# A transformer block's norm, made tile by tile inside the loop that produces its input

## The chip, the cores and the metric

## The reference

Two layers of a diffusion block over 256 context and 256 latent tokens of 1024 columns in float32. Cut to what matters here, a layer does this for its tokens (context and latent ones, each with its own modulation; in the last layer only the latent ones go on behind the mixers):

```python
hl = modulate(rms_norm(x, g_mix), mod[0], mod[1])
out = token_mixers(hl)                 # three branches; merge: (sum of gate * branch @ w) @ w_out
x = x + mod[2] * out
hl = modulate(rms_norm(x, g_ffn), mod[3], mod[4])
x = x + mod[5] * moe_ffn(hl)           # router, 8 of 64 experts per token, one shared expert

def rms_norm(x, g): return x * rsqrt(mean(x * x, -1) + EPS) * g
def modulate(h, shift, scale): return h * (1 + scale) + shift
```

## The kernel before

Tokens are tiled by 128: four tiles in layer 0 (`nt` is 4) and the two latent ones in layer 1 (`nt` is 2). X, the residual stream, stays in SBUF as token rows (`e.X[:, t]`, 128 tokens x 1024); `e.hT` holds the normed activations transposed, eight blocks `k` of 128 columns x 512 tokens.
The out-projection loop is the second block of `merge_stage`. TensorE first transposes the merged branches (`pieces`, L1471; ScalarE L1492 and VectorE L1502 split them into a high and a low part). Then it goes over `units`, ordered by column half j and then by tile t: units 0 to nt-1 make the first 512 columns of each tile, units nt to 2nt-1 the second. A unit is 24 products of 128x128 with 128x512, three for each of the eight blocks k (`products`, L330 and L332), and adds up in bank 4 + u % 4. ScalarE rounds the weights of the two halves (`split.round_high`, L352), VectorE leaves their low part (`leave_low`, L359). For each unit VectorE multiplies by the gate (L1512) and adds to X (L1516). In this block SyncE loads the gate's rows and the weights of the shared expert.

`norm_stage`, called with the tag "ffn" behind `end_part`, is one block over all tiles: VectorE makes the scale `e.Affn` (L548); it and ScalarE halve the tiles for the sums of squares (L552, L582); one Sqrt on ScalarE (L584); one reciprocal (L556) and one multiply that spreads the inverse root over diagonal matrices, one per tile (L558). TensorE multiplies each 128x128 piece of X with the diagonal, which transposes and scales it in one product (L574); VectorE (L524) and ScalarE (L526) take four blocks each out of PSUM with scale and shift into `e.hT`. The same function makes the norm ahead of the mixers, with the tag "mix". Its core for a tile:

```python
for k in range(KT):
    last = T.matmul(PS[:, 2 * i + k // 4, (k % 4) * P:(k % 4) * P + P], e.X[:, t, k * P:k * P + P], dg[:, i], start=True, stop=True)
```

The routing block (`shared_route_stage`) comes next. SyncE issues the router weights (L1649), a table (L1650) and eight pieces of expert weights (L1647). TensorE transposes a tile back to token form (L1744), makes the router products (L1824), the shared expert's gate-and-up products (L1750), ranks and positions; VectorE makes the choice of experts. Then follows `experts_stage`, which gathers token rows by DMA, transposes them (L1991) and multiplies with expert weights that stream in (L1956 issues them in the order that the routing found), and the sum of the results.

Of the kernel before, what the change touches and what calls it, by code (L numbers as in the profile page):

```python
# [18 lines left out]
P = 128  # L19
D, L = 1024, 2  # L20
KT = D // P
NCTX = NLAT = 256
NTOK = NCTX + NLAT
TT = NTOK // P
LAT0 = NCTX // P
# [67 lines left out]
class Plan:  # L93
# [5 lines left out]
    def __init__(self, l):  # L99
        fixed, groups = CLASSES[l]  # L100
        turns = sorted((x / times, g) for g, (group, times) in enumerate(groups) for x in range(times))
        order = [q for x, g in turns for q in groups[g][0]]
        many = [fixed] * FIXED + sorted(order, reverse=True)
        of = {q: [r for r in range(FIXED, NE) if many[r] == q] for q in set(order)}
        ranks = list(range(FIXED)) + [of[q].pop(0) for q in order]
        self.cap = [Q * q for q in many]
        self.where, self.ends = [0] * NE, {}
        self.blocks = [[] for b in range(sum(many) * Q // P)]
        self.quarters = []
        at = 0  # L110
        for r in ranks:
            self.where[r], end = at, at + self.cap[r]
            self.quarters += [(r, x) for x in range(0, self.cap[r], Q)]
            while at < end:
                slots = next(n for n in (P, P // 2, Q) if at % n == 0 and at + n <= end)
                self.blocks[at // P].append((r, at % P, slots, at - self.where[r]))
                self.ends[r] = at // P
                at += slots
        for b, parts in enumerate(self.blocks):
            if any(slots == Q for r, at, slots, first in parts):  # L120
                self.blocks[b] = [(r, at + x, Q, first + x) for r, at, slots, first in parts for x in range(0, slots, Q)]
        self.pieces = self.new_pieces(0, (0, 1))
        for b in range(len(self.blocks)):
            if b + 1 < len(self.blocks):
                self.pieces += self.new_pieces(b + 1, (0, 1))
            self.pieces += self.new_pieces(b, (2,))
        self.at = {x: i for i, x in enumerate(self.pieces)}
        self.prefetched = next(i for i, x in enumerate(self.pieces) if x[0] >= FIXED)
# [5 lines left out]
ALU = mybir.AluOpType  # L134
ACT = mybir.ActivationFunctionType
# [158 lines left out]
def layer(nc, a, e, l):  # L294
    need_ctx = l < L - 1
    tiles = list(range(TT)) if need_ctx else list(range(LAT0, TT))
    with ExitStack() as mix:

        e.hTh = e.sb(mix, f"hT_high{l}", [P, KT, NTOK], F32R)
        m = Space()  # L300
        m.aqT, m.aqT_r = e.sb_both(mix, f"aqT_{l}", [P, 4, NTOK])
        m.bqT, m.bqT_r = e.sb_both(mix, f"bqT_{l}", [P, 4, NTOK])
        m.cqT, m.cqT_r = e.sb_both(mix, f"cqT_{l}", [P, 4, NTOK])
        m.bkT = e.sb(mix, f"bkT_{l}", [P, 4, NTOK])
        m.ckT = e.sb(mix, f"ckT_{l}", [P, 4, NTOK])
        m.akT = e.sb(mix, f"akT_{l}", [P, 1, NTOK])
        m.misc = e.sb(mix, f"misc_{l}", [P, TT, 144])
        m.ck, m.ck_r = e.sb_both(mix, f"ck_{l}", [P, TT, 512])
        m.bv, m.bv_r = e.sb_both(mix, f"bv_{l}", [P, TT, 512])
        m.cv, m.cv_r = e.sb_both(mix, f"cv_{l}", [P, TT, 4, P + 1])  # L310
        if l == 0:
            e.fill = ModFill(nc, a, e)
            mod_stage(nc, a, e)
        norm_stage(nc, a, e, l, "mix", range(TT), e.Amix, 0)
        proj_stage(nc, a, e, m, l, tiles)
        attn_a_stage(nc, a, e, m, l, tiles)
        attn_b_stage(nc, a, e, m, l, tiles)
        mlstm_stage(nc, a, e, m, l, tiles)
        merge_stage(nc, a, e, m, l, tiles)
    e.end_part()  # L320
    norm_stage(nc, a, e, l, "ffn", tiles, e.Affn, 3)
    moe(nc, a, e, l, tiles)

# [1028 lines left out]
        sp.dma_start(dst[:, v], a["mod_rows"][l, v:v + 1, which * D:which * D + D].to_broadcast([P, D])).then_inc(done, 16)  # L1353

def merge_stage(nc, a, e, m, l, tiles):

    V, A, T, PS, sem = e.V, e.A, e.T, e.PS, e.sem
    nt = len(tiles)
# [6 lines left out]
    with ExitStack() as st, nc.Block() as block:  # L1366
# [10 lines left out]
        @block.sync  # L1377
        def _(sp):
            for c in range(6):
                e.sp_loads(sp, PLACE[l, "merge", c] + 1 + RING)  # L1380
                if l == 0 and c < 4:
                    rows = a["y_rows"].rearrange("(b p) d -> p b d", p=P)[:, c * ROWBLKS // 4:(c + 1) * ROWBLKS // 4]
                    sp.dma_start(rows, e.bc(e.cst[:, 0:D].unsqueeze(1), P, ROWBLKS // 4, D)).then_inc(e.s_rows_set, 16)
            e.sp_loads(sp, PLACE[l, "out", 0] + RING)
# [63 lines left out]
    with ExitStack() as st, nc.Block() as block:  # L1448
        s_yt, s_yh, s_ys, s_out, s_xu, s_om, s_rows = (sem(f"{n}{l}") for n in (
            "yT", "yT_high_stored", "yT_low_stored", "out_done", "x_updated", "out_gated", "mix_rows_loaded"))  # L1450
        YT = [m.aqT_r, m.bqT_r]
        rows = flat[:, 0:2 * D].rearrange("p (v d) -> p v d", v=2)
        og = e.sb(st, f"out_gated{l}", [P, 2, 512])
        split = Split(e, st, f"out{l}", [(PLACE[l, "out", j], [(k * 512, 512) for k in range(KT)]) for j in range(2)], KT)
        pieces = [(t, j) for t in tiles for j in range(2)]
        units = [(j, t) for j in range(2) for t in tiles]
        for j in range(2):
            e.freed[PLACE[l, "out", j]] = (s_out, nt * (j + 1))

        @block.sync  # L1460
        def _(sp):
            load_gate_rows(sp, a, l, 2, rows, s_rows)
            e.sp_loads(sp, PLACE[l, "shared", 0] + 1)

        @block.tensor
        def _(pe):
            for i, (t, j) in enumerate(pieces):
                if i >= 4:
                    pe.wait_ge(s_ys, i - 3)
                for k in range(4):  # L1470
                    last = T.transpose(PS[:, i % 4, k * P:k * P + P], YY[j][:, t, k * P:k * P + P], e.ident)  # L1471
                last.then_inc(s_yt, 1)
            for u, (j, t) in enumerate(units):
                toks = slice(t * P, t * P + P)
                if j == 0:
                    pe.wait_ge(s_ys, 2 * (u + 1))
                if u >= 4:
                    pe.wait_ge(s_om, u - 3)
                for k in range(KT):
                    if u % nt == 0:  # L1480
                        split.wait(pe, j, k)
                    yt = (high[k // 4][:, k % 4, toks], YT[k // 4][:, k % 4, toks])
                    used, last = products(T, PS[:, 4 + u % 4, :], yt, split.block(j, k, 0, 512), k == 0, k == KT - 1)
                    if u % nt == nt - 1:
                        used.then_inc(split.s_used, 1)
                last.then_inc(s_out, 1)

        @block.scalar
        def _(act):
            for i, (t, j) in enumerate(pieces):  # L1490
                act.wait_ge(s_yt, i + 1)
                A.activation(high[j][:, :, t * P:t * P + P], PS[:, i % 4, :].rearrange("p (k q) -> p k q", k=4),  # L1492
                             ACT.Copy).then_inc(s_yh, 1)
                if i == 1:
                    split.round_high(act, 0)
            split.round_high(act, 1)

        @block.vector
        def _(dve):
            for i, (t, j) in enumerate(pieces):  # L1500
                dve.wait_ge(s_yh, i + 1)
                V.tensor_tensor(YT[j][:, :, t * P:t * P + P], PS[:, i % 4, :].rearrange("p (k q) -> p k q", k=4),  # L1502
                                high[j][:, :, t * P:t * P + P].bitcast(F32), ALU.subtract).then_inc(s_ys, 1)
                if i == 1:
                    split.leave_low(dve, 0)
            dve.wait_ge(s_rows, 32)
            for u, (j, t) in enumerate(units):
                if u == nt - 1:
                    split.leave_low(dve, 1)
                v = 0 if t < LAT0 else 1  # L1510
                dve.wait_ge(s_out, u + 1)
                V.tensor_tensor(og[:, u % 2], PS[:, 4 + u % 4, :], rows[:, v, j * 512:j * 512 + 512],  # L1512
                                ALU.mult).then_inc(s_om, 1)
                dve.wait_ge(s_om, u + 1)
                xs = e.X[:, t, j * 512:j * 512 + 512]
                V.tensor_tensor(xs, xs, og[:, u % 2], ALU.add).then_inc(s_xu, 1)  # L1516

def moe(nc, a, e, l, tiles):
# [988 lines left out]
```

## Time and profile before

| | us |
|---|---|
| median of 3 runs | 2858.04 |
| lowest, highest | 2855.96, 2858.28 |
| the profiled execution | 2855.76 |
| its span, first to last instruction | 2853.9 |
| TensorE busy (share of the span) | 2244.1 (79%) |
| VectorE busy | 1000.4 (35%) |
| ScalarE busy | 591.2 (21%) |
| mean granted clock of TensorE | 0.884 |

The span is that of the profiled execution. An engine's share of busy time is a mean over stages with different limits, so it does not say what a change in one stage is worth. The granted clock is a share of 2.4 GHz: 1.00 is that level, 0.50 is 1.2 GHz, and a stretch between the two had both.

### The profile page before, as it was taken

How to read it: one execution, taken by the hardware profiler on the slowest of the kernel's cores; microseconds unless marked ns; L12 is line 12 of the kernel's file. 1: busy time of each engine (PE TensorE's matmuls, PEld its weight loads, DVE VectorE, ACT ScalarE, POOL GpSimd, SP SyncE). 2: the span in 40 equal slices, each digit the busy share in tenths (PEclk: the TensorE clock that was granted, in tenths of full speed). 3: DMA queues.
4: the chain of work that ended last, by engine and by line, in shares of the span. 5: the costliest groups of instructions: out<-in, count | busy, mean ns of one | idle time of the engine just before them, and what ended most of it. 6: DMA issues, size and time to landing. Idle time of an engine off the chain costs nothing. (4 is left out here: it accounts for less than half of the span.)

```text
span 2853.9 us, 32251 instructions
## 1 busy us (share of the span) xinstructions
PE 2244.1 (79%) x11946; PEld 1350.8 (47%) x11946; DVE 1000.4 (35%) x1979; ACT 591.2 (21%) x1190; POOL 214.7 (8%) x204
## 2 busy tenths in 40 slices
PE   5998886679997889998989159975698696777761
PEld 3886544468875444333333058854486332222220
DVE  3412554753433432111111562255664331111114
ACT  2323342033322111111111032233253110000000
POOL 0000000000000111111111500000000010111002
PEclk7999996889998889999999679976799898888995
DMA  5212562026614179999999632200143699999994
GB/s 231 89 46 103 192 233 94 30 89 250 251 74 175 45 274 401 420 419 418 412 409 401 218 136 75 94 39 0 45 162 133 262 358 420 420 418 417 415 381 151
DMA packets 102254, 656.48 MB, mean 230 GB/s; under 512 B 17552, under 2 KB 17552, under 8 KB 45136
## 3 DMA queue, kind: packets, MB, share of 16 engines
q1 hardware_dynamic: 74160, 578.85, 50.4%
q0 software_dynamic: 27936, 75.54, 7.0%
q8 instruction: 97, 1.59, 0.2%
q14 instruction: 61, 0.50, 0.1%
HBM read 614.96 MB, written 65.57 MB: 238 GB/s over the span
## 5 line engine op out<-in xcount | busy, mean ns | idle before, releaser
L2004 PE MATMUL banks<-weights,gatheredT 128*32 128x512 f32 (+2 forms) x3000 | 535.4, 633 | 97.9 <-DMA weights<-in_wexp 87.8
L2004 PEld LDWEIGHTS banks<-weights,gatheredT 128*32 128x32 f32 (+2 forms) x3000 | 173.4, 127 | 435.3 <-issue 432.3
L2027 PE MATMUL banks<-weights,actT 128*32 128x512 f32 (+2 forms) x1144 | 252.0, 644 | 46.1 <-DMA weights<-in_wexp 28.5
L2099 DVE COPY actT<-banks 128x256 f32<-128x256 f32 x73 | 31.0, 424 | 607.6 <-PE banks L2014 607.6
L332 PE MATMUL banks<-weights_r,hT_high 128*128 128x512 f32 (+1 forms) x592 | 229.6, 388 | 0.0
L2061 ACT ACTIVATE silu<-banks 128x256 f32<-128x256 f32 x73 | 28.1, 385 | 613.4 <-PE banks L2004 613.4
L2027 PEld LDWEIGHTS banks<-weights,actT 128*32 128x32 f32 (+2 forms) x1144 | 73.8, 130 | 152.4 <-issue 150.4
L2106 DVE COPY hT<-banks 128x512 f32<-128x512 f32 x73 | 50.5, 691 | 265.4 <-PE banks L2027 265.2
L1978 POOL DMA_INDIRECT y_rows<-hT,slot_row x73 | 73.7, 1009 | 927.2 <-DVE hT L2106 907.8
L330 PE MATMUL banks<-hT_high,weights_high_in 128*128 128x512 f32 (+1 forms) x336 | 127.4, 379 | 15.0 <-DVE weights_r L359 15.0
L1909 POOL TENSOR_TENSOR weights<-weights 128x256 f32<-128x256 f32 x6 | 10.4, 1726 | 1582.7 <-ACT weights L1877 1582.7
L2027 PE MATMUL banks<-more_weights,actT 128*32 128x512 f32 (+2 forms) x448 | 114.6, 647 | 16.2 <-DMA weights<-in_wexp 11.4
L359 DVE TENSOR_TENSOR weights_r<-weights,weights_high_in 128x512 fp32r<-128x512 f32 (+1 forms) x128 | 79.5, 658 | 135.4 <-ACT weights_high_in L352 135.4
L332 PEld LDWEIGHTS banks<-weights_r,hT_high 128*128 128x128 f32 x592 | 113.8, 192 | 21.7
L332 PE MATMUL banks<-hT_r,weights_high_in 128*128 128x512 f32 (+1 forms) x336 | 122.9, 366 | 0.0
L332 PE MATMUL banks<-hT_high,weights_r 128*128 128x512 f32 (+1 forms) x336 | 122.8, 366 | 0.0
L330 PE MATMUL banks<-weights_high_merge,hT_high 128*128 128x512 f32 x288 | 113.9, 396 | 4.9 <-DVE weights_r L359 4.9
L332 PE MATMUL banks<-weights_high_merge,hT_r 128*128 128x512 f32 x288 | 116.0, 403 | 0.0
L2068 ACT ACTIVATE hT<-banks 128x512 f32<-128x512 f32 x73 | 43.6, 597 | 302.4 <-PE banks L2027 302.4
L1991 PE MATMUL banks<-constants,hT 128*128 128x128 f32 x584 | 79.4, 281 | 24.3 <-DMA hT<-h_rows,slot_token 24.3
L359 DVE TENSOR_TENSOR weights_r<-weights,weights_high_merge 128x512 fp32r<-128x512 f32 x144 | 92.7, 687 | 8.1 <-ACT weights_high_merge L352 8.0
L352 ACT ACTIVATE weights_high_merge<-weights 128x512 fp32r<-128x512 f32 x144 | 85.1, 626 | 45.3 <-PE banks L332 16.2
(407 smaller groups left out, 3655.5 us busy)
## 6 DMA issues: line engine op xcount, KB each, us to landing
weights<-in_wexp SPq DMA_DIRECT2D x328, 1024.0 KB, 27.7
weights<-in_wseq SPq DMA_DIRECT2D x44, 2048.0 KB
more_weights<-in_wexp SPq DMA_DIRECT2D x56, 1024.0 KB, 27.4
weights<-in_wseq SPq DMA_DIRECT2D x14, 3072.0 KB
y_rows<-constants SPq DMA_DIRECT2D x4, 5632.0 KB, 25.1
h_rows<-weights SPq DMA_DIRECT2D x6, 512.0 KB, 3.0
weights<-in_wseq SPq DMA_DIRECT2D x2, 1088.0 KB
x_resident<-in_x SPq DMA_DIRECT2D x1, 2048.0 KB, 18.4
```

Source lines behind the costliest of these rows:

```text
L330: T.matmul(out, lh, rh, start=start, stop=False)
L332: return T.matmul(out, *second, start=False, stop=False), T.matmul(out, *third, start=False, stop=stop)
L352: self.e.A.activation(self.high[:, b, 0:width], w[:, at:at + width], ACT.Copy).then_inc(self.s_high, 1)
L359: self.e.V.tensor_tensor(self.e.ring_low[n % RING][:, at:at + width], w[:, at:at + width], self.high[:, b, 0:width].bitcast(F32), ALU.subt ...
L1978: G.indirect_dma_start(a["y_rows"], bass.IndirectOffsetOnAxis(ap=r.yidx[:, n:n + 1], axis=0), b.y[:, n % 2], None, bounds_check=nb * P - 1 ...
L1991: last = T.transpose(PS[:, k // 4, (k % 4) * P:(k % 4) * P + P], b.xg[:, p, k * P:k * P + P], e.ident)
L2004: last = T.matmul(PS[at:at + many, 2 + p, :], b.xT[:, p, 4 * c + k, at:at + many], weights(rank, c, k), start=c == k == 0, stop=c == 1 and ...
L2027: last = T.matmul(PS[at:at + many, 4 + j, :], b.acT[:, p, k, at:at + many], weights(rank, 2, 2 * k + j), start=k == 0, stop=k == 1)
L2061: A.activation(b.sl[:, p], PS[:, 2 + p, 0:DE], ACT.Silu).then_inc(s_sl, 1)
L2068: A.activation(b.y[:, p, 0:512], PS[:, 4, :], ACT.Copy).then_inc(s_ye, 1)
L2099: V.tensor_copy(b.acT[:, p].rearrange("p k t -> p (k t)"), PS[:, 6, 0:2 * P]).then_inc(s_at, 1)
L2106: V.tensor_copy(b.y[:, p, 512:D], PS[:, 5, :]).then_inc(s_ye, 1)
```

## The change

`norm_stage` is no longer called behind merge. Its work for the experts is done by a new class, `TileNorm`, for one tile at a time in the engine programs of the out-projection loop. As soon as both halves of a tile's X are written (a unit with j = 1), ScalarE squares and sums that tile and takes the Sqrt, VectorE takes the reciprocal and makes the tile's diagonal, and TensorE multiplies the tile with it behind the next unit's products; the two engines store the result into `e.hT` one unit later still. All sums of squares are ScalarE's now. PSUM banks 0 to 3, free behind the first transposes, alternate by tile. Squares, sums and diagonals lie in buffers of the mixers that are no longer read. Six semaphores come with the class, and the eight of the norm stage go.

```diff
--- before.py
+++ after.py
@@ -318,7 +318,6 @@
         mlstm_stage(nc, a, e, m, l, tiles)
         merge_stage(nc, a, e, m, l, tiles)
     e.end_part()
-    norm_stage(nc, a, e, l, "ffn", tiles, e.Affn, 3)
     moe(nc, a, e, l, tiles)
 
 
@@ -1353,6 +1352,59 @@
         sp.dma_start(dst[:, v], a["mod_rows"][l, v:v + 1, which * D:which * D + D].to_broadcast([P, D])).then_inc(done, 16)
 
 
+class TileNorm:
+
+
+    def __init__(self, e, l, tag, tiles, scale, shift, squares, ms, dg):
+        self.e, self.l, self.tiles, self.scale, self.shift = e, l, tiles, scale, shift
+        self.squares, self.ms, self.dg = squares, ms, dg
+        self.s_sc, self.s_rs, self.s_dg, self.s_tp, self.s_va, self.s_vb = (e.sem(f"{x}_{tag}{l}") for x in (
+            "scale_ready", "inv_rms", "inv_rms_diag_ready", "transposed", "evac_dve", "evac_act"))
+
+    def scales(self, g):
+        e = self.e
+        e.V.scalar_tensor_tensor(self.scale[:], e.modc[:, self.l, self.shift + 1], 1.0, e.bc(g.unsqueeze(2), P, KT, 2),
+                                 ALU.add, ALU.mult).then_inc(self.s_sc, 1)
+
+    def rms(self, act, i):
+        e, ms = self.e, self.ms[:, i:i + 1]
+        e.alink(e.A.activation(self.squares, e.X[:, self.tiles[i]], ACT.Square, accum_out=ms))
+        e.A.activation(ms, ms, ACT.Sqrt, bias=e.eps, scale=1.0 / D).then_inc(self.s_rs, 1)
+
+    def inverse(self, dve, i):
+        e, ms = self.e, self.ms[:, i:i + 1]
+        dve.wait_ge(self.s_rs, i + 1)
+        e.vlink(e.V.reciprocal(ms, ms))
+        e.V.tensor_scalar(self.dg[:, i], e.ident, ms, None, ALU.mult).then_inc(self.s_dg, 1)
+
+    def bank(self, i, k):
+        return self.e.PS[:, 2 * (i % 2) + k // 4, (k % 4) * P:(k % 4) * P + P]
+
+    def transposes(self, pe, i):
+        e = self.e
+        pe.wait_ge(self.s_dg, i + 1)
+        if i >= 2:
+            pe.wait_ge(self.s_va, i - 1)
+            pe.wait_ge(self.s_vb, i - 1)
+        for k in range(KT):
+            last = e.T.matmul(self.bank(i, k), e.X[:, self.tiles[i], k * P:k * P + P], self.dg[:, i], start=True, stop=True)
+        last.then_inc(self.s_tp, 1)
+
+    def store(self, eng, i, on_dve):
+        e, t = self.e, self.tiles[i]
+        v = 0 if t < LAT0 else 1
+        eng.wait_ge(self.s_sc, 1)
+        eng.wait_ge(self.s_tp, i + 1)
+        for k in range(0, 4) if on_dve else range(4, KT):
+            dst = e.hT[:, k, t * P:t * P + P]
+            sc, sh = self.scale[:, k, v:v + 1], e.modc[:, self.l, self.shift, k, v:v + 1]
+            if on_dve:
+                last = e.V.tensor_scalar(dst, self.bank(i, k), sc, sh, ALU.mult, ALU.add)
+            else:
+                last = e.A.activation(dst, self.bank(i, k), ACT.Identity, bias=sh, scale=sc)
+        last.then_inc(self.s_va if on_dve else self.s_vb, 1)
+
+
 def merge_stage(nc, a, e, m, l, tiles):
 
     V, A, T, PS, sem = e.V, e.A, e.T, e.PS, e.sem
@@ -1452,6 +1504,8 @@
         rows = flat[:, 0:2 * D].rearrange("p (v d) -> p v d", v=2)
         og = e.sb(st, f"out_gated{l}", [P, 2, 512])
         split = Split(e, st, f"out{l}", [(PLACE[l, "out", j], [(k * 512, 512) for k in range(KT)]) for j in range(2)], KT)
+        norm = TileNorm(e, l, "ffn", tiles, e.Affn, 3, m.cqT[:, 0:2].rearrange("p j q -> p (j q)"), m.akT[:, 0, 0:nt],
+                        m.cqT[:, 2].rearrange("p (t q) -> p t q", t=TT))
         pieces = [(t, j) for t in tiles for j in range(2)]
         units = [(j, t) for j in range(2) for t in tiles]
         for j in range(2):
@@ -1484,6 +1538,11 @@
                     if u % nt == nt - 1:
                         used.then_inc(split.s_used, 1)
                 last.then_inc(s_out, 1)
+                if u > nt:
+                    if u == nt + 1:
+                        pe.wait_ge(s_ys, 2 * nt)
+                    norm.transposes(pe, u - nt - 1)
+            norm.transposes(pe, nt - 1)
 
         @block.scalar
         def _(act):
@@ -1494,9 +1553,16 @@
                 if i == 1:
                     split.round_high(act, 0)
             split.round_high(act, 1)
+            for i in range(nt):
+                act.wait_ge(s_xu, nt + i + 1)
+                norm.rms(act, i)
+                if i:
+                    norm.store(act, i - 1, False)
+            norm.store(act, nt - 1, False)
 
         @block.vector
         def _(dve):
+            norm.scales(e.colp[:, l, KT:2 * KT])
             for i, (t, j) in enumerate(pieces):
                 dve.wait_ge(s_yh, i + 1)
                 V.tensor_tensor(YT[j][:, :, t * P:t * P + P], PS[:, i % 4, :].rearrange("p (k q) -> p k q", k=4),
@@ -1514,6 +1580,11 @@
                 dve.wait_ge(s_om, u + 1)
                 xs = e.X[:, t, j * 512:j * 512 + 512]
                 V.tensor_tensor(xs, xs, og[:, u % 2], ALU.add).then_inc(s_xu, 1)
+                if j == 1:
+                    norm.inverse(dve, u - nt)
+                    if u > nt:
+                        norm.store(dve, u - nt - 1, True)
+            norm.store(dve, nt - 1, True)
 
 
 def moe(nc, a, e, l, tiles):
```

## Rows read from the trace of the kernel before

**Rows 1.** The page, the span in 40 slices: DMA busy in tenths, and GB/s.
```profile
...
DMA  5212562026614179999999632200143699999994
GB/s 231 89 46 103 192 233 94 30 89 250 251 74 175 45 274 401 420 419 418 412 409 401 218 136 75 94 39 0 45 162 133 262 358 420 420 418 417 415 381 151
```

**Rows 2.** The DMA view of layer 0, 866 to 902 us.
```profile
...
DMA packets 2, 0.02 MB, mean 1 GB/s; under 512 B 0, under 2 KB 0, under 8 KB 0
```

**Rows 3.** Timeline of VectorE (DVE), layer 0: start, us, engine, line, operation, [idle before <-releaser].
```profile
...
860.92 0.69 DVE L1512 TENSOR_TENSOR out_gated<-banks,cv 128x512 f32<-128x512 f32 x1 [3.15 <-PE banks L332]
...
877.72 0.69 DVE L1512 TENSOR_TENSOR out_gated<-banks,cv 128x512 f32<-128x512 f32 x1 [4.18 <-PE banks L332]
878.45 0.69 DVE L1516 TENSOR_TENSOR x_resident<-x_resident,out_gated 128x512 f32<-128x512 f32 x1
885.41 0.17 DVE L548 SCALAR_TENSOR_TENSOR a_ffn<-mod_cols,col_params 128x16 f32<-128x16 f32 x1 [6.27 <-PEq L240]
...
889.90 0.18 DVE L556 RECIPROCAL ms_ffn<-ms_ffn 128x4 f32<-128x4 f32 x1 [1.78 <-ACT ms_ffn L584]
890.11 0.69 DVE L558 TENSOR_TENSOR inv_rms_diag_ffn<-constants,ms_ffn 128x512 f32<-128x512 f32 x1
```

**Rows 4.** Timeline of ScalarE (ACT), layer 0.
```profile
...
885.62 1.06 ACT L582 ACTIVATE squares_ffn<-x_resident 128x1024 f32<-128x1024 f32 x1 [29.90 <-DVE a_ffn L548]
886.58 0.19 ACT L582 ACTIVATION_READ_ACCUMULATOR squares_ffn<-x_resident 128x1 f32 x1
...
888.20 1.28 ACT L584 ACT_TABLE_LOAD   x1 [0.25 <-DVE ms_ffn L552]
889.50 0.30 ACT L584 ACTIVATE ms_ffn<-ms_ffn,epsilon 128x4 f32<-128x4 f32 x1
...
900.88 1.50 ACT L526 ACTIVATE hT<-banks,mod_cols,a_ffn 128x128 f32<-128x128 f32 x4 [0.28 <-PE banks L574]
```

**Rows 5.** Timeline of SyncE (SP), then of TensorE (PE), layer 0.
```profile
...
902.66 0.33 SPq L1649 DMA_DIRECT2D weights<-in_wr  x1
...
890.86 9.99 PE L574 MATMUL banks<-inv_rms_diag_ffn,x_resident 128*128 128x128 f32 x64 [13.17 <-DVE inv_rms_diag_ffn L558]
902.70 1.07 PE L1744 MATMUL banks<-constants,hT 128*128 128x128 f32 x8 [1.85 <-PEq L508]
905.39 7.08 PE L1824 MATMUL banks<-hT,weights 128*64 128x512 f32 x16 [1.62 <-DMA weights<-in_wr]
```

**Rows 6.** Timeline of VectorE, SyncE, then TensorE, layer 1.
```profile
...
2195.01 0.69 DVE L1512 TENSOR_TENSOR out_gated<-banks,cv 128x512 f32<-128x512 f32 x1 [4.12 <-PE banks L332]
...
2201.80 0.18 DVE L548 SCALAR_TENSOR_TENSOR a_ffn<-mod_cols,col_params 128x16 f32<-128x16 f32 x1 [5.37 <-PEq L240]
...
2213.58 0.33 SPq L1649 DMA_DIRECT2D weights<-in_wr  x1
...
2205.70 6.08 PE L574 MATMUL banks<-inv_rms_diag_ffn,x_resident 128*128 128x128 f32 x32 [10.72 <-DVE inv_rms_diag_ffn L558]
...
2216.24 3.67 PE L1824 MATMUL banks<-hT,weights 128*64 128x256 f32 x16 [1.55 <-DMA weights<-in_wr]
```

**Rows 7.** Windows: us, each engine's busy time (instructions), granted clock (PEclk), DMA share, GB/s.
```profile
...
838.00:877.70 39.70, 39.69 (x171) 31.63 (x169) 14.85 (x22) 5.06 (x8) 0.00 (x0) 1.00 0.20 80
877.70:890.80 13.10, 0.00 (x0) 0.00 (x0) 4.89 (x9) 3.88 (x6) 0.00 (x0) 0.69 0.00 1
890.86:894.68 3.82, 3.82 (x18) 3.82 (x19) 0.00 (x0) 0.00 (x0) 0.00 (x0) 0.50 0.02 4
897.31:899.10 1.79, 1.79 (x18) 1.79 (x17) 1.37 (x5) 1.51 (x5) 0.00 (x0) 1.00 0.00 0
922.20:940.00 17.80, 16.42 (x70) 11.59 (x70) 6.28 (x29) 3.09 (x7) 0.00 (x0) 0.71 0.39 154
2272.00:2280.00 8.00, 8.00 (x60) 3.16 (x64) 0.69 (x1) 0.60 (x1) 1.36 (x2) 0.80 0.47 127
```

**Rows 8.** Timeline of TensorE, the start of layer 1's expert stage.
```profile
...
2268.31 1.97 PE L1991 MATMUL banks<-constants,hT 128*128 128x128 f32 x8 [9.69 <-DMA hT<-h_rows,slot_token]
```

## The prediction

> **What bounds the kernel now.** I began with the page's forty slices [rows 1]: two long stretches, one per layer, have the DMA engines at 9 tenths and 400 to 420 GB/s; these are the expert stages, which run at the rate at which weights arrive. Work taken out of them would gain little. The change lies ahead of them, in slices where DMA is low. So the next view asks whether anything is in flight there that keeps its own time: between 866 and 902 us the DMA moved 0.02 MB [rows 2]. The reader is to see that nothing there waits for a fixed arrival: merge, norm, routing and experts follow each other behind block ends, and a microsecond taken out ahead of the routing block moves the DMA-bound stretch behind it earlier whole.
>
> Then the timeline of that stretch. In layer 0 the last out product is done when VectorE starts its gating at 877.72; the last update of X ends at 879.14, and VectorE's first instruction of the norm stage starts 6.27 us later, at 885.41 [rows 3]. In that gap no engine computes: it holds the block's end, SyncE's clearing of the part's semaphores one by one, and the next block's start. The norm ends with ScalarE's evictions at 902.38 [rows 4], and SyncE issues the router weights, its first instruction of the routing block, at 902.66 [rows 5]; so a block end without the clearing costs about 0.3 us. From mark to mark, 877.72 to 902.66, layer 0 spends 24.94 us; layer 1, 2195.01 to 2213.58, spends 18.57 [rows 6]. All of it is on the path.
>
> **What goes, what comes.** Both stretches go, except what must still follow the last out product. I rebuild that for the last tile from the same rows; T is the moment at which VectorE can start the last gating.
>
> Gate and add on VectorE, 1.42 (877.72 to 879.14). To ScalarE 0.04 (VectorE ends at 885.58, the Square starts at 885.62). Square of 1024 columns with its accumulator read, 885.62 to 886.77, 1.15. Another 0.04 to start the Sqrt, an estimate by the same hand-over, and 0.30 for it. To VectorE 0.10 (889.80 to 889.90); reciprocal to the next start, 0.21 [rows 3, 4]. The diagonal is now one tile's, 128 columns by a tensor_scalar. No row has that; it lies between the 0.17 of the shortest VectorE row and the 0.69 of the 512-column multiply that it replaces [rows 3]; I take 0.25, nearer the lower end, since it has a quarter of the columns. To PE 0.06 (890.80 to 890.86, [rows 5]). Together T + 3.57. Then the tile's eight transposing products at full clock, 1.79, as the third tile's window [rows 7], and four evictions on each of two engines, the longer 1.50 [rows 4]. The stage ends at T + 6.86.
>
> The other tiles' transposes go into PE's stream. In layer 0 they come after unit 5, after unit 6 and after unit 7; two stand ahead of the last unit's products, and since PE is busy throughout that loop [rows 7] nothing hides them: T moves by 2 x 1.79 = 3.58. The third falls into the wait for the last diagonal, T to T + 3.57: free. In layer 1, with two tiles, none precedes the last unit and T stays.
>
> Do the waits in the loop cost? PE's transposes after unit 5 need tile 0's diagonal. Unit 4 is done at 860.92 and units end 5.60 apart (three in the 16.80 us to 877.72, [rows 3]), so unit 5 ends at 866.52. The chain for tile 0 is the 3.57 from above with a table load of 1.28 [rows 4] in it: 865.8. The margin is 0.7 us; what the chain exceeds it by would be lost once per layer. What queues behind VectorE's wait for the Sqrt is the next gating, due at 866.52 as well. For later tiles a unit takes 5.60 + 1.79 = 7.4 us, while VectorE needs 3.6 and an eviction on top: no wait.
>
> SyncE is passed by nothing: in the norm block it only waited. The moved steps issue no DMA. The scale's 0.17 us on VectorE moves to the start of the out-projection block, where VectorE waits for transposes: free, 0.17 without that cover. Six semaphores join the part cleared behind the merge, eight leave the one cleared behind the experts. Layer 0's first part has seven more than layer 1's, and the gaps are 6.27 and 5.37 us [rows 3, 6], so at most 0.13 each; two fewer per layer gain 0 to 0.3; I take 0.
>
> Layer 0: 3.58 + 6.86 + 6.27 = 16.71 instead of 24.94, 8.23 less. Layer 1: 6.86 + 5.37 = 12.23 instead of 18.57, 6.34 less. Together 14.57 us.
>
> **What is given back: the clock.** The granted clock, 1.00 in the out loop, averages 0.69 over the idle 877.7 to 890.8; the first tile behind it runs at 0.50, the 1.2 GHz level, in 3.82 us, the third at 1.00 in 1.79 [rows 7]. So it is the norm's transposes that today pay for the return to 2.4 GHz: 9.99 - 4 x 1.79 = 2.83 us in layer 0 [rows 5], 6.08 - 2 x 1.79 = 2.50 in layer 1 [rows 6]. The routing block behind them starts at full speed; its eight transposes took 1.07 us after a pause of 1.85 [rows 5]. Those 2.83 and 2.50 are part of the stretches removed. But now PE pauses for the evictions, the clearing and the start, 1.50 + 6.27 + 0.3 = 8.1 us (7.2 in layer 1), and then meets the routing block. I take it as starting at 0.50. Its transposes then take 1.97, as the gather's do after a pause of 9.69 [rows 8]; they stay inside the 2.7 us until the router weights land, so that is free. The router products behind them, 7.08 and 3.67 us at full clock [rows 5, 6], are on the path and pay: nothing if the clock stays up, at most the 2.83 and 2.50 that the norm paid. Nearest is the gather's start, which also has transposes, a short wait and then long products: it lost 8 x (1 - 0.80) = 1.6 [rows 7]. I take 2.2, between it and the norm: 4.4 for both layers.
>
> The Trainium skill (TensorE: Matmul & The Clock Gate, "What's actually happening") makes the throttled state the default, which activity releases. It speaks against this change, for the removed transposes were that activity; the trace agrees, with 0.50 on the first tile.
>
> Sum: 14.57 - 4.4 = 10.2 us less. The profiled execution took 2855.76 us (span 2853.9), 2.3 below the median of 2858.04. Taken off its own time that is 2845.6, off the median 2847.8. I forecast 2848.
>
> **Rivals.** *The clock does not fall* in the shorter pause: the 4.4 us stay, 2843.5. For it: the mean of 0.69 says that part of today's pause ran at 1.00. Against: the new pause is only a third shorter.
>
> *Table loads in the tail.* Today the Squares come ahead of the one table load for Sqrt [rows 4]; now a Square follows a Sqrt. If the two don't share a table, both reload for the last tile, 2 x 1.28 per layer, 5.1 in all: 2853. For it: no row shows a Square behind a Sqrt. Against: the evictions follow the Sqrt with no load, and the Square followed the merge's Sigmoid with none.
>
> The skill (ScalarE: Activation LUTs, "What ACT_TABLE_LOAD costs") adds a drain to the load, some 2.66 us per switch; by it this rival would cost 10.6 and leave 2858. The trace differs: the Sqrt started 1.30 us after its load did.
>
> *Swallowed in the routing.* From 922 to 940 us the granted clock is 0.71, with PE busy 16.42 us [rows 7]. If the new start moves that to 0.50, it costs 16.42 x (0.71/0.50 - 1) = 6.9, and at most as much in layer 1: 13.8, up to 2862; with half of it 2855, no change that shows. For it: small products there are on the path. Against: some 7 us of long products lie in between.
>
> *Slower.* The clock stays at half through the router products and the first gate-and-up products (16 of the router's shape in either layer, so some 7.1 us each at full clock): 7.08 + 7.1 + 3.67 + 7.1 = 25 us lost in place of 4.4, 2868. It decides from 7.3 us lost per layer. Against: the norm's products, lighter than these, were back at 1.00 within two tiles.
>
> **Numbers.** Forecast 0.60 (own range 2845 to 2851), clock stays up 0.10, table loads 0.08, swallowed 0.16, slower 0.06. A difference of 0.2%, 5.7 us, is about what a measurement of this kernel can tell. Faster by more: the first two and a little of the third and fourth, 0.72; within: 0.21; slower: 0.07. The range 2842 to 2856 takes in the clock that stays up, the table loads and half of the swallowing.
>
> **What would show it.** No idle of PE in the out loop, 1.8 us per tile of transposes there; 6.9 us from the last gating's start to the last eviction; the same gap of about 6 us behind it; one table load ahead of the first Sqrt and none in the tail; layer 0's router products at about 9.3 us instead of 7.08; the routing block 8.2 and 6.3 us nearer to the merge's end; expert stages of unchanged length. A second table load, PE waiting for tile 0's diagonal, or products still at 0.50 behind the router's would prove me wrong.

## The result, and the profile after

The changed kernel takes 2838.1 us (median of 22 runs, 2819.39 to 2856.54), the kernel before 2853.84 us in 22 runs beside it (2838.89 to 2861.73). The ratio is 0.9946, 95% interval 0.9929 to 0.9962: 15.4 us less, between 10.8 and 20.3. Three more sets gave 0.9933 (0.9910 to 0.9956), 0.9929 (0.9905 to 0.9952) and 0.9943 (0.9922 to 0.9965). The forecast was 10.2 us less and a time of 2848 within 2842 to 2856. The direction came true; the time lies below the range, 9.9 us under the forecast. The three runs shown ahead lay within 2.4 us of each other, while 22 scatter over more than 20 us around a median that is 4.2 us lower; the other 5 to 6 us are the subject of the experiments.

First the tail. VectorE's timeline in layer 0 after the change, against [rows 3]:

```profile
861.40 0.69 DVE L1578 TENSOR_TENSOR out_gated<-banks,cv 128x512 f32<-128x512 f32 x1 [3.09 <-PE banks L331]
...
865.65 0.16 DVE L1377 RECIPROCAL akT<-akT 128x1 f32<-128x1 f32 x1 [2.83 <-ACT akT L1372]
865.85 0.29 DVE L1378 TENSOR_SCALAR cqT<-constants,akT 128x128 f32<-128x128 f32 x1
866.95 0.69 DVE L1578 TENSOR_TENSOR out_gated<-banks,cv 128x512 f32<-128x512 f32 x1 [0.81 <-PE banks L331]
...
874.29 0.69 DVE L1578 TENSOR_TENSOR out_gated<-banks,cv 128x512 f32<-128x512 f32 x1 [2.62 <-PE banks L331]
...
881.64 0.69 DVE L1578 TENSOR_TENSOR out_gated<-banks,cv 128x512 f32<-128x512 f32 x1 [2.62 <-PE banks L331]
882.37 0.69 DVE L1582 TENSOR_TENSOR x_resident<-x_resident,out_gated 128x512 f32<-128x512 f32 x1
884.60 0.16 DVE L1377 RECIPROCAL akT<-akT 128x1 f32<-128x1 f32 x1 [1.54 <-ACT akT L1372]
884.80 0.29 DVE L1378 TENSOR_SCALAR cqT<-constants,akT 128x128 f32<-128x128 f32 x1
```

Tile 0's diagonal is done at 866.14, 0.81 us ahead of the end of unit 5 at 866.95: the margin, forecast at 0.7 us, held. Units then come 7.35 us apart, 5.60 and 1.75 of transposes. ScalarE (against [rows 4]) loads one table ahead of the first Sqrt and none in the tail:

```profile
864.02 1.28 ACT L1372 ACT_TABLE_LOAD   x1
865.32 0.30 ACT L1372 ACTIVATE akT<-akT,epsilon 128x1 f32<-128x1 f32 x1
...
883.09 1.06 ACT L1371 ACTIVATE cqT<-x_resident 128x1024 f32<-128x1024 f32 x1 [4.47 <-DVE x_resident L1582]
884.06 0.19 ACT L1371 ACTIVATION_READ_ACCUMULATOR cqT<-x_resident 128x1 f32 x1
884.27 0.29 ACT L1372 ACTIVATE akT<-akT,epsilon 128x1 f32<-128x1 f32 x1
...
887.29 1.50 ACT L1404 ACTIVATE hT<-banks,mod_cols,a_ffn 128x128 f32<-128x128 f32 x4 [1.33 <-PE banks L1390]
```

From the last gating to the last eviction's end: 881.64 to 888.79, 7.15 us. SyncE's first issue of the routing, then TensorE up to the second gate-and-up products, layer 0 (against [rows 5]):

```profile
895.27 0.33 SPq L1720 DMA_DIRECT2D weights<-in_wr  x1
```
```profile
885.14 2.05 PE L1390 MATMUL banks<-cqT,x_resident 128*128 128x128 f32 x16 [1.75 <-DVE cqT L1378]
895.31 1.94 PE L1815 MATMUL banks<-constants,hT 128*128 128x128 f32 x8 [8.12 <-PEq L240]
897.93 9.84 PE L1895 MATMUL banks<-hT,weights 128*64 128x512 f32 x16 [0.68 <-DMA weights<-in_wr]
...
917.53 0.44 PE L1828 MATMUL banks<-constants,weights 128*128 128x128 f32 x2 [1.55 <-POOL weights L1980]
917.96 2.44 PE L1845 MATMUL banks<-expert_mask,constants 128*128 128x64 f32 x20
920.24 1.06 PE L1848 MATMUL banks<-expert_mask,constants 128*128 128x64 f32 x8
921.22 0.63 PE L1850 MATMUL banks<-constants,expert_mask 128*64 128x1 f32 x8
921.78 3.70 PE L1838 MATMUL banks<-weights,weights 128*128 128x512 f32 x8
...
930.49 0.92 PE L1821 MATMUL banks<-weights,hT 128*128 128x512 f32 x1 [1.41 <-DVE expert_order L1792]
```

The pause is the forecast's 8.1 us, the transposes behind it are slow (from here on a cold start; with the clock still up it is a warm one), and the router products take 9.84 instead of 7.08: 2.76 lost. In layer 1 (against [rows 6]), by the timelines of SyncE and TensorE, the issue is 12.79 us behind the last gating (2185.20) instead of 18.57, and 1.65 are lost:

```profile
2197.99 0.33 SPq L1720 DMA_DIRECT2D weights<-in_wr  x1
```
```profile
2200.61 5.32 PE L1895 MATMUL banks<-hT,weights 128*64 128x256 f32 x16 [0.64 <-DMA weights<-in_wr]
```

Windows of this kernel (columns as in [rows 7]) give the clock: dropped in the pause, 0.50 behind it, mixed in the router products, and then 1.00 where the kernel before had 0.71:

```profile
887.20:895.30 8.10, 0.00 (x0) 0.02 (x1) 1.36 (x4) 1.50 (x4) 0.00 (x0) 0.66 0.00 1
895.30:897.90 2.60, 1.94 (x8) 1.55 (x8) 0.00 (x0) 0.00 (x0) 0.00 (x0) 0.50 0.59 188
897.93:907.80 9.87, 9.84 (x16) 2.76 (x16) 0.59 (x2) 0.00 (x0) 0.00 (x0) 0.72 0.99 390
917.50:930.50 13.00, 11.56 (x71) 8.26 (x71) 6.32 (x30) 3.10 (x7) 0.00 (x0) 1.00 0.31 122
2200.60:2206.00 5.40, 5.32 (x16) 2.86 (x16) 0.59 (x2) 0.03 (x1) 0.00 (x0) 0.69 0.94 333
```

That last reading is the surprise. The work from the transposes L1828 to the second gate-and-up products, "the middle" from here on, took 12.96 us (917.53 to 930.49); in the kernel before, from 922.23 to 940.06, 17.83:

```profile
922.23 0.44 PE L1757 MATMUL banks<-constants,weights 128*128 128x128 f32 x2 [1.55 <-POOL weights L1909]
...
940.06 1.52 PE L1750 MATMUL banks<-weights,hT 128*128 128x512 f32 x2 [1.41 <-DVE expert_order L1721]
```

So the 2.76 lost in layer 0's router products came back, and 2 us more. In layer 1 nothing came back: the same stretch, again from the transposes of the shared expert's first product to the second gate-and-up products, takes 10.40 us in this profile and 10.32 in that of the kernel before.

### The profile page after: what moved, and what is told of

It is laid out like the page before. It is cut to its first block and busy times, and to the rows that moved or that the text cites. A ratio compares the mean times of both kernels' runs of the same rounds, so it can differ in the third digit from the quotient of the medians.

```text
span 2840.2 us, 32248 instructions
## 1 busy us (share of the span) xinstructions
PE 2235.4 (79%) x11946; PEld 1348.3 (47%) x11946; DVE 997.9 (35%) x1981; ACT 595.8 (21%) x1200; POOL 216.5 (8%) x204
```

## The experiments

Every profile is read by the same marks, which are starts of rows in microseconds behind the gating of the second half's first tile (860.92 in [rows 3], 861.40 above). Issue is that of the router weights; router runs from the router products to the transposes ahead of the sigmoid; experts is the first transposes of gathered tokens.

```
                    layer 0                           layer 1           experts
                    issue  router  middle  experts    issue   experts   0 + 1
before              41.74    7.76   17.83   148.30    24.11     78.84   227.14
before_again        41.64    7.76   17.83   150.62    24.10     78.87   229.49
before_third        41.16    7.76   17.82   147.59    24.13     78.75   226.34
after               33.87   10.52   12.96   137.37    18.34     74.80   212.17
after_again         33.92    8.93   17.83   143.82    18.34     75.31   219.13
after_third         33.86   10.67   12.95   137.48    18.33     74.78   212.26
after_fourth        33.87   10.59   12.96   138.33    18.33     74.97   213.30
layer0_only         33.85   10.56   12.96   138.25    24.10     82.22   220.47
layer1_only         41.80    7.76   17.83   150.46    18.35     75.95   226.41
warm                35.21    7.76   17.82   141.61    19.58     74.70   216.31
warm_mid            33.86    7.76   17.84   142.60    18.92     72.74   215.34
warm_short          33.86    9.87   16.17   142.68    18.33     75.10   217.78
norm_twice          49.27    9.12   17.83   160.62    28.06     85.22   245.84
before_early_clear  36.15    9.45   16.15   144.02    20.00     75.54   219.56
early_clear         29.30    9.37   17.85   136.96    14.10     71.39   208.35
early_clear_again   29.30    9.62   16.17   137.31    14.09     71.62   208.93
early_warm          29.55    7.77   16.17   135.80    15.69     74.47   210.27
```

**The two kernels again.** Edit: none.

> The kernel before, unchanged, for a second profile. In the first one the middle of layer 0's routing (from the transposes of the shared expert's first product to the second gate-and-up products) took 17.83 us at a low clock; in the changed kernel's profile the same work took 12.96 us. Theory chance: the clock there falls or not by where the stretch happens to lie, in either kernel; then 17.83 need not come again, and the time is the same as before. Theory start: a routing block that starts warm, right behind the norm's transposes, always meets it; then 17.8 us within 0.3 comes again. Layer 1's same stretch: 10.3 us in both.

> The changed kernel, unchanged, for a second profile and more times. Both theories: 10 to 20 us faster than before; router products 9.3 to 9.9 us in layer 0 and 5.0 to 5.6 us in layer 1, as they start at half clock; the routing block's first issue 7.9 and 5.8 us nearer to the merge's end. Theory chance: the middle of layer 0's routing takes anything from 13 to 18 us. Theory start: 13.0 us within 0.3, as in the first profile.

Before_again gave a ratio of 1.0005 (0.9988 to 1.0022); router and middle are what they were. After_again gave 0.9933, and its middle took 17.83, not 12.96. TensorE's timeline of it, the same rows as above:

```profile
915.95 0.44 PE L1828 MATMUL banks<-constants,weights 128*128 128x128 f32 x2 [1.55 <-POOL weights L1980]
916.37 3.62 PE L1845 MATMUL banks<-expert_mask,constants 128*128 128x64 f32 x20
919.79 1.91 PE L1848 MATMUL banks<-expert_mask,constants 128*128 128x64 f32 x8
921.63 1.01 PE L1850 MATMUL banks<-constants,expert_mask 128*64 128x1 f32 x8
922.57 6.20 PE L1838 MATMUL banks<-weights,weights 128*128 128x512 f32 x8
...
933.78 0.70 PE L1821 MATMUL banks<-weights,hT 128*128 128x512 f32 x1 [1.41 <-DVE expert_order L1792]
```

The 4.87 us are in the products: 3.62 for 2.44, 1.91 for 1.06, 1.01 for 0.63, 6.20 for 3.70. Its window has 0.71 where the first profile had 1.00:

```profile
915.95:933.80 17.85, 16.44 (x71) 11.51 (x71) 6.30 (x30) 3.09 (x7) 0.00 (x0) 0.71 0.32 129
```

So theory start, always 13.0 us, falls. But chance in either kernel is not what the table shows: the kernel before has 17.8 each time, the changed one 13.0 three times out of four.

> The changed kernel, unchanged, once more, beside the two warm kernels on the same chip. 0.993 to 0.9955 against before. Router products and the middle of the routing in layer 0 together: 23.5 us or 26.8 us, the two values that cold starts have shown, and not the 25.6 us of every warm start.

> The kernel before, unchanged, once more. Same as before within 3 us; the router products at 7.76 us up to the sigmoid's transposes and the middle of layer 0's routing at 17.8 us, 25.6 together, as in each of the warm starts so far.

After_third gave 0.9929, before_third 1.0012 (0.9993 to 1.0030). Router and middle add up to 25.6 in each profile of before, and in the changed kernel to 23.5, 26.8, 23.6 and, in after_fourth, 23.6.

**One layer at a time.** Edit, for layer 0 (for layer 1 the other way round); the loop's new calls have the same condition:

```diff
     e.end_part()
+    if l != 0:
+        norm_stage(nc, a, e, l, "ffn", tiles, e.Affn, 3)
     moe(nc, a, e, l, tiles)
```

> The change in layer 0 alone; layer 1 keeps its norm stage. By the sum of the prediction, layer 0's share is 6 us; by the first pair of profiles 10.9 us up to the experts' first transposes, of which 4.9 are the middle of the routing at a higher clock. Theory chance: over many runs about 6 to 8 us less, 0.9975. Theory start (a cold start spares the middle of the routing): 10 to 11 us less, 0.996. In the profile layer 1 is as before: 24.1 us from the gating of the second half's first tile to the router weights' issue.

> The change in layer 1 alone; layer 0 keeps its norm stage. Forecast for layer 1: 6.3 us less up to the routing, 2.2 given back by the clock, 4.1 in all; the first pair of profiles has 5.8, 1.6 and 4.1. Both theories: 4 us less, 0.9986. Theory start: layer 0's middle of the routing takes 17.8 us as in the kernel before; theory chance: 13 to 18.

Timed, layer 0 alone gave 0.9990 (0.9963 to 1.0017), layer 1 alone 0.9973 (0.9950 to 0.9995). The first interval only just reaches the 10.6 us that its profile shows in layer 0 against the mean of before, and that profile's layer 1, whose code is that of the kernel before, lost 3.4 us: its middle took 11.98 us at a granted clock of 0.72, where the profile of before has 10.32 at 0.84, and the way from there to the experts 30.2 instead of 28.5. At this scatter the sets do not divide the gain by layer. By the marks layer 1 alone gives 2.9 us (forecast 4.1) and layer 0 alone 10.6 (forecast 6).

**The added part by itself.** Edit: the old stage called as well.

```diff
     e.end_part()
+    norm_stage(nc, a, e, l, "ffn", tiles, e.Affn, 3)
     moe(nc, a, e, l, tiles)
```

> The changed kernel with the old norm stage called behind merge as well, so that the norm is made twice with the same result. It prices the added part alone, with the removed part put back. My theory: against the kernel before, the two transposes in layer 0's loop cost 3.9 us and the tail behind the last update of X 5.6 us in each layer, together 15 us more, 1.005; the router products take 7.1 and 3.7 us, as behind the norm's transposes TensorE is warm. Rival, that the loop's additions are hidden by other work and only the removed stage counts: same as before within 3 us.

The ratio is 1.0046 (1.0025 to 1.0066), 13 us more, so the additions are not hidden. The issue is 7.8 and 3.9 us later than before, not the 9.5 and 5.6 that my expectation implies. Its router stretch in layer 0 was slow (9.12), against my expectation, and that without the long pause:

```profile
901.22 1.07 PE L1816 MATMUL banks<-constants,hT 128*128 128x128 f32 x8 [1.85 <-PEq L508]
904.95 8.45 PE L1896 MATMUL banks<-hT,weights 128*64 128x512 f32 x16 [2.65 <-DMA weights<-in_wr]
```

The routing's transposes stand 1.85 us behind those of the old norm, as in the kernel before, and take 1.07 at a granted clock of 1.00; only then did the clock fall, to 0.84 on average over the router products. In layer 1 these took 5.35 instead of 3.67.

**A warm start.** Edit (24 and 20 products; in warm_short 17 and 13, in warm_mid 20 and 17); SyncE's clearing runs beside it:

```diff
-        def end_part():
+        def end_part(busy=0):
             with nc.Block() as block:
+                if busy:
+                    @block.tensor
+                    def _(pe):
+                        for i in range(busy):
+                            T.matmul(PS[:, 7, 0:P], X[:, TT - 1, (i % KT) * P:(i % KT) * P + P], ident, start=True, stop=True)
...
-    e.end_part()
+    e.end_part(24 if l == 0 else 20)
     moe(nc, a, e, l, tiles)
```

> The changed kernel with TensorE kept busy by idle products of X with the identity while SyncE clears semaphores behind merge (24 products in layer 0, 20 in layer 1); the computation is the same. My theory, that the pause drops the clock and the router products pay for it: they take 7.1 and 3.7 us again, 2.7 and 1.6 us less than in the changed kernel, the gap stays at 6.5 us, and up to the end of the router products 4.4 us are gained. Rival, that the products are slow for another reason (the earlier expert weight stream, or cold code): 9.8 and 5.3 us as in the changed kernel. For the middle of the routing: if a warm start is what leads to the low clock there, layer 0's stretch goes back to 17.8 us and eats the gain; if it is chance, anything from 13 to 18.

The ratio is 0.9960 (0.9939 to 0.9980). The router products are back at full speed (7.76 to the sigmoid's transposes), so in the changed kernel their loss comes from the idle gap, as forecast; norm_twice shows that they can be slow without it. The issue is 1.3 us later in each layer, since the products outlasted the clearing, and the middle is 17.82. Beside after_again it was slower, 2843.16 against 2835.85.

> As the warm kernel, with fewer products of X with the identity (17 in layer 0, 13 in layer 1), as the first ones outlasted the clearing and held the routing back by 1.3 us. Both theories: the router weights are issued as early as in the changed kernel (33.9 and 18.3 us behind the gating of the second half's first tile), and the router products take 7.1 and 3.7 us. Theory price (as predicted: a cold start costs what the router products lose): 4.4 us faster than the changed kernel in timed runs, about 0.992 against before. Theory evens out (what a cold start loses in layer 0's router products it wins back on average in the middle of the routing, which a warm start has always met at 17.8 us so far): within 2 us of the changed kernel, and the middle of layer 0's routing at 17.8 us.

> As the warm kernel with 20 and 17 products, to end with the clearing. The router weights are issued at 33.9 to 34.3 and 18.3 to 18.8 us behind the gating of the second half's first tile, as in the changed kernel, and the router products take 7.1 to 8 and 3.7 to 4.5 us. Theory price: 3 to 4.4 us faster than the changed kernel beside it. Theory evens out: as fast as the changed kernel within 3 us, or slower, as the middle of layer 0's routing takes 16 to 18 us behind a warm start.

Warm_short, 0.9943 (0.9923 to 0.9964), did not stay warm: its router stretch took 9.87. Warm_mid did, with the changed kernel's issue in layer 0 and 0.6 us later in layer 1. TensorE's timeline, layer 0:

```profile
875.18 4.70 PE L245 MATMUL banks<-constants,x_resident 128*128 128x128 f32 x40 [1.91 <-PEq L1506]
881.39 1.07 PE L1821 MATMUL banks<-constants,hT 128*128 128x128 f32 x8 [1.50 <-PEq L240]
883.95 7.08 PE L1901 MATMUL banks<-hT,weights 128*64 128x512 f32 x16 [1.48 <-DMA weights<-in_wr]
```
```profile
901.21 3.57 PE L1851 MATMUL banks<-expert_mask,constants 128*128 128x64 f32 x20
...
907.36 6.25 PE L1844 MATMUL banks<-weights,weights 128*128 128x512 f32 x8
```

> The changed kernel, unchanged, on the same chip as the two others. 0.993 to 0.995 against before. Up to the experts' first transposes 137 to 144 us in layer 0 and 75 us in layer 1, counted from the gating of the second half's first tile.

Warm_mid gave 0.9941 (0.9918 to 0.9964), after_fourth beside it 0.9943 (0.9922 to 0.9965). Taking the cold start away gained nothing that can be measured. In layer 0 the 2.8 us of the router products were lost again in the middle (17.84 for 12.96). Layer 1 kept its gain: the middle took 8.70 us instead of 10.40, and the experts come after 72.74 instead of 74.8 to 75.3. Theory price would have had 3 to 4.4 us less; the timed sets, with intervals of 12 to 13 us, do not exclude that, but up to the experts warm_mid took 215.34 us over both layers, against 214.22 for the mean of the changed kernel.

**The gap itself.** Edit (in the kernel before likewise; the semaphores are released behind the stage):

```diff
+    old = list(e.part_sems)
     with ExitStack() as st, nc.Block() as block:
...
             load_gate_rows(sp, a, l, 2, rows, s_rows)
+            for s in old:
+                sp.sem_clear(s)
             e.sp_loads(sp, PLACE[l, "shared", 0] + 1)
```

> The kernel before with the same early clearing. My theory: the gap behind merge shrinks from 6.27 and 5.37 to 1.5 us, 4.5 us less per layer, some 9 us in all, 0.997; the norm's first transposes still start at half clock, since TensorE still waits for the sums of squares, 7 us in all. Rival: the gap stays, same as before.

> The changed kernel with early clearing, once more, beside the changed kernel. By the gap alone 8.8 us faster than it; with the cold starts of both alike, 6 to 9 us less in timed runs, about 0.990 to 0.991 against before. Rival, that the freed time is lost again in the routing: within 3 us of the changed kernel.

> The early clearing together with six products of X with the identity in the short rest of the gap. Structure alone: the routing starts 8.9 us earlier than in the changed kernel over both layers, some 22 us ahead of before, 0.992. Theory price: the router products take 7.1 and 3.7 us, another 4 us, 0.9905 to 0.991. Theory evens out: no more than the early clearing gave, 0.992, with the middle of layer 0's routing at 17.8 us.

The gap is the clearing: in early_clear the last eviction ends at 888.31 (886.81 and 1.50) and the issue follows 1.91 us behind, by the timelines of ScalarE and SyncE,

```profile
886.81 1.50 ACT L1407 ACTIVATE hT<-banks,mod_cols,a_ffn 128x128 f32<-128x128 f32 x4 [1.33 <-PE banks L1393]
```
```profile
890.22 0.33 SPq L1728 DMA_DIRECT2D weights<-in_wr  x1
```

where it was 6.48 behind 888.79. The issue is 4.6 and 4.2 us earlier than in the changed kernel. Before_early_clear gave 0.9956 (0.9931 to 0.9981), 12.5 us, where 9 were expected and its interval holds them; it too met slow router products in layer 0 (8.78 us) 1.85 us behind the old norm's transposes, with the routing's transposes between them at full speed (1.07). Early_clear gave 0.9930 twice (0.9898 to 0.9961; 0.9904 to 0.9957); early_warm 0.9921 (0.9892 to 0.9949). Beside after_fourth, early_clear_again had a median of 2835.33 against 2833.86. So the 8.8 us do not show as 8.8: router and middle took 27.2 and 25.8 us instead of mostly 23.5, and up to the experts 5 to 6 us are left against the mean of the changed kernel (208.35 and 208.93 against 214.22). No version is shown to beat it in time. Early_clear also missed an expectation: its pause on TensorE is 3.55 us, and the clock was low behind it all the same,

```profile
890.26 1.94 PE L1823 MATMUL banks<-constants,hT 128*128 128x128 f32 x8 [3.55 <-PEq L240]
```

with 1.94 us for the transposes that took 1.07 behind warm_mid's pause of 1.50. Nor did early_warm keep it in layer 1: behind pauses of 1.91 and 0.30 us the routing's transposes took 1.64 and the router products 5.35 instead of 3.67.

## Why the prediction was wrong

*What bounds it, and that a gain ahead of the routing passes on.* Right: in the profiles the experts start 13.4 us sooner on average over both layers (227.66 over three of before, 214.22 over four of after). The timed 15.4 has this inside its interval; what lies between is below the scatter and stays open.

*Removed and added work.* Right, within 1 us. Two transposes ahead of the last unit moved it by 3.4 to 3.7 (forecast 3.58); tail 7.15 (6.86; the last transposes, which stand alone, took 2.05 instead of 1.79); gap 6.48 (6.27). At the issue of the router weights 7.87 and 5.77 us are gained; forecast 8.23 and 6.34. The margin, the one table load and the free third transposes came as forecast. The rival of the table loads did not happen.

*What is given back: the clock.* This is the step that failed. Its size for the router products was right in the first profile, 2.76 + 1.65 = 4.41 against 4.4, and 2.8 to 4.6 over all four; so was the cause, as warm and warm_mid show. Wrong was to book it as a loss of the whole: "I take 2.2 ... 4.4 for both layers" ended at the router products. In layer 0 the middle of the routing ran at 1.00 instead of 0.71 in three of four profiles of the changed kernel (and in layer0_only), 4.87 us less; from the router products to the second gate-and-up products a cold start took 32.6 us against 34.7 of before, and 35.8 where the middle stayed slow. I had this stretch as the rival "swallowed", and only as a further loss from 0.71 to 0.50; the opposite move, from 0.71 to 1.00, was in the same row and had no chance. Warm_mid shows the balance in layer 0: with the loss taken away, the gain is gone as well. As means of the table's profiles, 13.4 us are gained at the issue (forecast 14.57), 4.0 go in the router stretches of both layers, 3.7 come back in layer 0's middle, and 0.3 in the rest, 13.4 up to the experts; the forecast had 10.2 because it had nothing for the 3.7.

The premise beside it, that the old norm's transposes hand the routing a clock at full speed, holds in the three profiles of before and not in norm_twice and before_early_clear, which lost 1.4 and 1.7 us in layer 0's router products behind the same 1.85 us pause. So the long pause came with the loss in every profile of the changed kernel, but is not needed for it.

The Trainium skill says of such starts that their length differs from run to run (TensorE: Matmul & The Clock Gate, "What's actually happening"). The trace agrees: the same router products took 8.25 to 9.98 us in four profiles of the changed kernel.

*The rivals.* "Clock does not fall" and "slower" did not come; the clock fell and rose within the router products.

*The range.* It was laid around a median of three runs that lay closer together than the kernel's scatter. From the wider median, 2853.84, the same sum gives 2843.6, inside the old range and 5.5 us above what was measured; and 15.4 us less than the old median would be 2842.6, inside it as well. It took both, the missing term and the high median, to leave the range; the second was the luck of three runs.

Open is why a cold start spares the middle in some profiles and not in others: in four of the ten with slow router products in layer 0 (three of the changed kernel's four) it took 12.96, in none of the seven with fast ones. The table has the two tied: where the router took 10.5 or more, the middle took 12.96; where it took 9.9 or less, 16 to 18. What decides it was not tried, so that the cold start is what spares the middle is not shown.

## What to carry to other kernels

A low clock is not a cost of one place: where light stretches follow each other, a loss moved to one can be given back in the next, as in layer 0 here and not in layer 1, so price the whole stretch up to the next long dense stage, and in both directions. A stage's own profile is one draw; three runs close together say little of the scatter. And look at the gaps in which no engine works: here 4.2 to 4.6 us of each were semaphores cleared one by one.

## What the runs showed of the hardware

Clearing a semaphore on SyncE costs some 0.06 us: 81 and 74 such instructions were moved, for 4.6 and 4.2 us. Identity, Square and Sqrt ran on ScalarE in turn behind one table load of 1.28 us. TensorE's clock was low (0.50) behind a pause of 3.55 us and not behind warm_mid's of 1.50; but it also fell in the router products of norm_twice and before_early_clear, which stood behind pauses of 1.85 and at most 2.65 us, so the length of the last pause alone does not tell it. The Trainium skill (ScalarE: Activation LUTs, "What ACT_TABLE_LOAD costs") counts some 2.66 us per switch with a drain; here, as before the change, the Sqrt starts 1.30 us after its load (864.02 to 865.32), and the measurement decides.
